# Residual chunks loaded six ahead, a halo tile per chunk, gate outputs over 24 places, next input tile loaded in the up stage

## The diff under test

Four things. The float32 residual chunks go to eight places (four `xft` tiles, the two `sgt` tiles, and two `xft` tiles again), so that six loads are issued at the head of a pass, now on GpSimd's queue, and two after the first chunks of mix; in the first pass only the loads that overwrite the identity and the halo scratch name those. The eight halo outputs have a place each. The outputs of F's gate rotate over 24 places (`apre` and 16 halves of `res`) in place of 8. The bf16 load of the input tile for the pass after next is issued in the up stage in place of ahead of mix.

```diff
-        u0h = [cvb[1][:, HL * i:HL * i + HL] for i in range(2)]
+        u0h = [cvb[1][:, HL * i:HL * i + HL] for i in range(8)]
+        ust = [(apre[:, k, :], ("apre", k)) for k in range(8)]
+        for k in range(16):
+            o = (k % 2) * (T // 2)
+            ust.append((res[:, k // 2, o:o + T // 2].bitcast(BF16), ("ust", k)))
...
-            stt(apre[:, j, :], sgt[r][:], 1.0, ps[bv][:, :], ALU.add, ALU.mult,
-                reads=[("ps", bv), ("sgt", r)], writes=[("apre", j)])
+            ub, uid = ust[rt("ust", 24)]
+            stt(ub, sgt[r][:], 1.0, ps[bv][:, :], ALU.add, ALU.mult,
+                reads=[("ps", bv), ("sgt", r)], writes=[uid])
...
-            ru = rt("u0h", 2)
+            ru = rt("u0h", 8)
...
+        xfb = xft + sgt + xft[:2]
+        xfid = [("xft", 0), ("xft", 1), ("xft", 2), ("xft", 3), ("sgt", 0), ("sgt", 1), ("xft", 0), ("xft", 1)]
+
         def xload(i, e_):
-            S.dma("act", xfsem[e_ % 4], xft[e_ % 4][:], xblk[i, :, e_, :], reads=[],
-                  writes=[("xft", e_ % 4)] + (["ident4", ("hsm", 0), ("hsm", 1)] if i == 0 else []))
+            S.dma("pool" if e_ < 6 else "act", xfsem[e_], xfb[e_][:], xblk[i, :, e_, :], reads=[],
+                  writes=[xfid[e_]] + ({0: ["ident4"], 1: [("hsm", 0), ("hsm", 1)]}.get(e_, []) if i == 0 else []))
...
-                if e_ + 4 < 8:
-                    xload(i, e_ + 4)
+                if e_ + 6 < 8:
+                    xload(i, e_ + 6)
...
-            for e_ in range(4):
+            for e_ in range(6):
                 xload(i, e_)
...
             stage_S3(i, M, s3_each)
-            if i + 2 < NPASS:
-                x_load(i + 2)
             stM = stC if last else stD
             stage_mix(i, M, R, stM)
...
             def up_each(f, i=i, last=last):
+                if f == 4 and i + 2 < NPASS:
+                    x_load(i + 2)
```

More of the change, by code:

```diff
@@ L180, in build_nc @@
         xhsem = S.new_sem("xh")
-        xfsem = [S.new_sem(f"xf{i}") for i in range(4)]
+        xfsem = [S.new_sem(f"xf{i}") for i in range(8)]
         osem = [S.new_sem(f"o{i}") for i in range(NTT)]
@@ L312, in F_gate @@
             act(sgt[r][:], ps[bgk][:, :], AF.Tanh, reads=[("ps", bgk)], writes=[("sgt", r)], scale=0.5)
-            stt(apre[:, j, :], sgt[r][:], 1.0, ps[bv][:, :], ALU.add, ALU.mult,
-                reads=[("ps", bv), ("sgt", r)], writes=[("apre", j)])
+            ub, uid = ust[rt("ust", 24)]
+            stt(ub, sgt[r][:], 1.0, ps[bv][:, :], ALU.add, ALU.mult,
+                reads=[("ps", bv), ("sgt", r)], writes=[uid])
             rel(bv, bgk)
-            S.dma("sp", udsem[i % 2][j], u0d[j, :, HL + i * T:HL + (i + 1) * T], apre[:, j, :],
-                  reads=[("apre", j)], writes=[("u0d", i % 2, j)])
+            S.dma("sp", udsem[i % 2][j], u0d[j, :, HL + i * T:HL + (i + 1) * T], ub,
+                  reads=[uid], writes=[("u0d", i % 2, j)])
         def F_mm(i, j, bv, bgk):
@@ L610, in stage_mix @@
                        reads=[("wsl", s)] + [(mid, kc) for kc in range(8)], writes=[("ps", b)])
-                rx = e_ % 4
-                stt(rbuf[:, e_, :], xft[rx][:], ALPHA, ps[b][:, :], ALU.mult, ALU.add,
-                    reads=[("xft", rx), ("ps", b)], writes=[(rid, e_)])
+                stt(rbuf[:, e_, :], xfb[e_][:], ALPHA, ps[b][:, :], ALU.mult, ALU.add,
+                    reads=[xfid[e_], ("ps", b)],
+                    writes=[(rid, e_)] + ([("ust", 2 * e_), ("ust", 2 * e_ + 1)] if i == 0 else []))
                 rel(b)
```

## What the kernel has to compute

```python
p = x @ w_in                              # B_a | C_a | v_a | val_b | gate_b | g_a | g_b
y_a = (b_a * conv3(c_a * v_a)) @ w_out_a
u = val_b * sigmoid(gate_b)
y_b = silu(layernorm(conv31(u) + bias)) @ w_out_b
mix = (sigmoid(g_a) * y_a + sigmoid(g_b) * y_b) @ w_o
x1 = layernorm(alpha * x + mix)
out = layernorm(alpha * x1 + relu(x1 @ w_up)**2 @ w_down)
```

## Baseline

| | |
|---|---|
| time, median of 3 runs | 2360.0 us (2352.53 to 2712.24) |
| the profiled execution | 2376.16 us |
| span of its slowest core (core 7), all cores | 2374.6 us (2337.7 to 2374.6) |
| TensorE busy | 2196.1 us (92%) |
| VectorE, ScalarE, GpSimd busy | 860.3, 904.7, 590.8 us |
| chain that ended last: matmuls, DMA | 77%, 14% |
| the largest DMA pieces of that chain | xft<-xblk 5%, u0d<-apre 3%, u0d<-cvb 2% |
| the first chunk of S1A in the third pass | 24 matmuls of 128x512 in 5.34 us |
| one load xft<-xblk, issue to landing | 6.2 us (median of 64) |
| one store u0d<-apre, issue to landing | 16.8 us (median of 64) |

### Profiler output for the unedited kernel

One profiled execution on the slowest core, in us unless ns is written; L12 is line 12 of the kernel. 1 busy time (PEld: TensorE's weight loads), 2 busy tenths in 40 slices (PEclk: granted clock), 3 DMA queues, 4 the chain that ended last, 5 costly groups with the idle time before them and its releaser, 6 DMA issues.

```text
span 2374.6 us, 33279 instructions; the slowest of 8 cores (2337.7 to 2374.6 us)
## 1 busy us (share of the span) xinstructions
PE 2196.1 (92%) x11568; PEld 969.5 (41%) x11568; DVE 860.3 (36%) x1199; ACT 904.7 (38%) x1422; POOL 590.8 (25%) x476
## 2 busy tenths in 40 slices
PE   7797696899996999899989999999979999999996
PEld 3343242344442444344434443444434444444342
DVE  2111152370335233542346134703371337224303
ACT  1111131256323633364335533563346234632541
POOL 1000030141426042413233133303340326031211
PEclk9899798999998999999999999999989999999887
DMA  9989857679896677654665457454755465345341
GB/s 150 133 129 143 178 149 160 178 174 207 197 208 179 179 176 240 196 169 153 188 194 163 159 180 213 143 170 160 209 157 171 142 208 178 141 163 175 111 156 70
DMA packets 110900, 400.69 MB, mean 169 GB/s; under 512 B 13712, under 2 KB 54928, under 8 KB 71824
## 3 DMA queue, kind: packets, MB, share of 16 engines
q1 hardware_dynamic: 84672, 306.21, 41.4%
q0 software_dynamic: 8784, 60.89, 17.9%
q10 hardware_dynamic: 17280, 31.46, 3.9%
HBM read 425.78 MB, written 58.79 MB: 204 GB/s over the span
## 4 chain that ended last, share of the span: by engine, by line
PE 77%; DMA 14%; DVE 4%; issue 2%; ACT 1%; POOL 1%; another core or an unknown queue 0%; DVEq 0%; ACTq 0%; SPq 0%; POOLq 0%
PE ps L268 72%; DMA xft<-xblk 5%; PE ps L419 5%; DMA u0d<-apre 3%; DMA u0d<-cvb 2%; DMA yblk<-tt 1%; DVE sgt L291 1%; DVE sumS L278 1%; DMA h<-wblk 1%; DMA wbf<-wsl 1%; POOL tt L278 1%; DMA wsl<-wblk 1%; DVE tt L278 0%; DVE sbf L278 0%
## 5 line engine op out<-in xcount | busy, mean ns | idle before, releaser
L268 PE MATMUL ps<-xbf,wsl 128*128 128x512 bf16 x2624 | 609.2, 385 | 4.4 <-DVE cvh L278 1.9
L268 PE MATMUL ps<-bx,wsl 128*128 128x512 bf16 x2560 | 581.5, 385 | 7.3 <-ACT bx L274 7.3
L268 PE MATMUL ps<-h,wsl 128*128 128x512 bf16 x2496 | 558.1, 387 | 3.0 <-DMA wsl<-wblk 2.2
L274 ACT ACTIVATE tA<-ps 128x512 f32<-128x512 f32 x448 | 264.9, 595 | 424.0 <-PE ps L268 400.4
L268 PEld LDWEIGHTS ps<-xbf,wsl 128*128 128x128 bf16 x2624 | 255.9, 99 | 329.2 <-issue 44.8
L268 PEld LDWEIGHTS ps<-bx,wsl 128*128 128x128 bf16 x2560 | 251.8, 99 | 323.9 <-issue 55.0
L268 PEld LDWEIGHTS ps<-h,wsl 128*128 128x128 bf16 x2496 | 247.6, 99 | 309.7 <-issue 53.9
L278 POOL TENSOR_TENSOR tt<-tt,rstd 128x512 f32<-128x512 f32 x178 | 242.6, 1363 | 102.2 <-ACT rstd L274 79.7
L268 PE MATMUL ps<-xbf,h 128*128 128x512 bf16 x1024 | 234.4, 391 | 29.7 <-DMA h<-wblk 17.4
L278 POOL TENSOR_TENSOR tt<-res,mu 128x512 f32<-128x512 f32 x112 | 156.2, 1395 | 420.1 <-DMA yblk<-tt 229.5
L278 POOL TENSOR_TENSOR tt<-u,mu 128x512 f32<-128x512 f32 x66 | 89.6, 1357 | 589.5 <-ACT mu L274 533.5
(11 more groups left out here) (62 smaller groups left out, 1177.8 us busy)
## 6 DMA issues: line engine op xcount, KB each, us to landing
wsl<-wbf SPq DMA_DIRECT2D x240, 1024.0 KB, 5.8
rep<-u0d SPq DMA_DIRECT2D x256, 135.0 KB, 4.0
wbf<-wblk POOLq DMA_DIRECT2D x24, 1024.0 KB, 25.8
xft<-xblk ACTq DMA_DIRECT2D x64, 256.0 KB, 6.2
wsl<-wblk POOLq DMA_DIRECT2D x16, 1024.0 KB, 12.7
yblk<-tt ACTq DMA_DIRECT2D x56, 256.0 KB, 7.0
xbf<-xblk POOLq DMA_DIRECT2D x13, 1024.0 KB, 13.8
u0d<-apre SPq DMA_DIRECT2D x64, 128.0 KB, 16.8
```

The costliest lines, as they stand in the source:

```text
L268: last = e.matmul(bank_ap, lhsT=l, rhs=r, start=(start and idx == 0), stop=(stop and idx == n - 1))
L274: S.op("act", lambda e: e.activation(out=out, in_=in_, func=func, bias=bias, scale=scale), reads=reads, writes=writes)
```

## A guess before measuring

TensorE was taken to set the time, the change winning back only its waits: 57 + 10 + 14 + 10 = 91 us, cut to 85 for weight waits, off 2360, giving 2275 us, range 2245 to 2315.

## Timing with the edit

Run time went down by 3.2%.

The kernel after takes 2279.01 us (median of 4 runs), beside 2356.27 us before: a ratio of 0.9677 (95% interval 0.9654 to 0.9701), or 76 us less by the ratio (the medians differ by 77). The ratio leaves out runs in which the cores of one die ran at a lower granted clock, as in the 2712 us run of before.

The account below looks back on a forecast made before the run.

Parts of the forecast that it names:

- the residual: TensorE's waits at the layer-norm sums, once a pass: residual chunks there earlier win 57 us, faster matmuls after stops 10.
- 57 at the stops: At the layer-norm sums, 57 us of TensorE's 65.4 us of waits go; some stays in the second pass.
- 10 of clock: Eight matmuls after each long stop take about 1.8 us instead of 3.53; six stops give about 10 us.
- the names: First pass: residual loads naming the same scratch wait for each other and hold up ScalarE; separate names win 14 us.
- the first stage: Halo and gate waits, 33.7 and 12.1 us: the wait moves to the first convolution, so only 10 us are won.
- allowance for weight waits: Loads moved into S3 and up cost some weight waits, so 85 us is taken off instead of 91.
- the second pass's stop: At the second pass's layer-norm sums, some of the 17.5 us stop stays, because late stores are also behind it.
- The way to no gain: Residual loads on GpSimd's queue delay weights, about 11 us a pass, ending at about 2360 us; within 2% 0.11.

## Review

### Why the prediction was right, and which of its terms were off

The main cause of the measured 76 us is that the 1 MB load of the next input tile no longer runs beside the residual loads of mix. Moved alone, with nothing else changed, it made the kernel 31.6 us faster (ratio 0.9866, 0.9835 to 0.9897); put back alone, in the kernel after, it cost 19 us. In the third pass, residual chunks that were asked for just as late as before landed in 4.5 to 6.7 us where they took 11.7 to 13.4, and TensorE's stop at the layer-norm sums there fell from 6.92 to 1.69 us. The other parts follow: separate scratch names alone 18 us, the first stage's extra places 14.6 us (by their undoing), and chunks loaded six ahead 9.4 us (by their undoing, and hardly clear of its interval). That is 74 of 76.

- **The time and the sum.** 2275 us was forecast and 2279 measured. The terms were 67 for the residual (57 at the stops and 10 of clock), 14 for the names and 10 for the first stage, 91 together, and 85 after an allowance for weight waits. Measured by the runs: 41 (31.6 and 9.4), 18 and 14.6. By the stages of the profiled executions the residual is worth about 51 (45 in five passes, 2 in the second, 4 in the first), the names 21 and the first stage 7 to 12. Either way the residual's term was too large, by 16 to 26 us, and the names' too small by 4 to 7. That the total missed by only 9 is in part luck: these errors and the allowance of 6 go against each other.
- **The residual, 67 us: the right stop, a mis-sized term.** The prediction gave two reasons in one sentence: chunks requested too late, and the tile's load beside them. It did not weigh them. The runs do: over the third to seventh pass, which the whole change shortens by 45 us, the tile's move alone wins 37.5 and six chunks ahead alone win 23; they overlap, since either removes the larger part of the same stop. With the tile's load back in its old place the two chunks still asked for in mix took 15.7 to 16.5 us to land, and a stop of 7.13 us stood in the third pass. The kernel before told this already: its seventh pass loads no tile, its chunks landed in 5.3 to 8.0 us, and its stop was 1.72 us.
- **Where the term was too large.** The stops themselves fell by what was counted, from 65.0 to 7.9 us in the mean of the cores, 57 us. What was off is their worth, in two passes. In the first, about half of the stop belonged to the names (9.1 to 4.7 us with the names alone). In the second, the stop fell from 16.3 to 7.5 us, but the pass became only 2.2 us shorter: on core 7 the waits for weights that are cast as they load rose from 2.2 to 10.6 us, all of it in that pass. It takes 259 to 266 us in every kernel that was run.
- **What is left of the second pass's stop.** The prediction left some of it, for late stores, and the trace agrees. The last two chunks are still asked for late, for another reason. Core 3 of the kernel after:

```profile
685.08 1.26 POOL L282 TENSOR_TENSOR tt<-res,mu 128x512 f32<-128x512 f32 x1 [21.42 <-DMA yblk<-tt]
...
687.84 0.81 ACT L278 ACTIVATE tt<-tt,pv_s 128x512 f32<-128x512 f32 x1 [14.99 <-POOL tt L282]
...
693.64 0.35 ACTq L101 DMA_DIRECT2D xft<-xblk  x1
...
698.48 0.69 DVE L295 SCALAR_TENSOR_TENSOR res<-xft,ps 128x512 f32<-128x512 f32 x1 [13.47 <-DMA xft<-xblk]
...
703.68 0.58 PE L272 MATMUL ps<-sbf,ones 128*128 128x512 bf16 x1 [10.60 <-DVE sbf L282]
```

  GpSimd waits 21.42 us for a store of the output to free its tile, ScalarE 14.99 us for GpSimd, and the last two residual chunks stand behind that in ScalarE's list. They land within 4.7 us of being asked for, but VectorE has by then waited 13.47 us, and TensorE stops for 10.60.
- **The clock.** Ten us were counted for six stops, because eight matmuls behind a stop took 3.53 us in place of about 1.8. In the five passes the stops sum to 39.6 us before and to 0.4 after, and the passes became 45 us shorter; the 6 us on top are of the size counted for the four long stops there (about 7). The granted clock, median of cores 0 to 3, went from 0.965 to 0.981.
- **The names, 14 us: right, somewhat small.** In the first pass each of four loads listed the same three scratch tiles as written, so each waited for the one before, and ScalarE spent 31.28 us issuing them; with the names apart, 4.74 us. That is worth 18 us, more than TensorE's wait of 13.9, and the stop at the end of the pass shrank with it.
- **The first stage, 10 us of 46: right (7 to 15 measured).** The halo's wait of 33.7 us moved to the first convolution, which now waits 32.9 us on the same core: its input is read back from late stores, in a stretch in which the DMA engines are 0.92 busy (0.95 before). The extra places did not make the slowest stores land sooner: on core 7 the slowest takes 88.0 us (51.9 before), and SyncE, which issues them, now stands up to 23.3 us in a single issue (at most 1.0 before). With the old places back, a 33.72 us stop returned and the kernel lost only 14.6.
- **The way to no gain did not come.** It was that residual loads on GpSimd's queue would delay weights by about 11 us a pass. Weight waits rose in the second pass alone, and with the same loads on ScalarE's queue the kernel took as long (ratio 0.9673 beside 0.9677). The Trainium skill, page "DMA: Bandwidth & Descriptors", section "Issuing engines are not separate DMA queues", says that DMAs from the scalar, sync and gpsimd engines run on the same 16 DMA engines and interleave. The runs agree: the queue made no difference that shows, while a large load on GpSimd's queue doubled the landing time of residual loads on ScalarE's.

What stays open: why the second pass does not get shorter. Its output stores and weight casts were not taken away, so that they bound it is read from the trace and was not tried.

### What to carry to other kernels

A late load has two cures, asking earlier and taking away what it shares the DMA engines with; before building the first, compare its landing time with a pass in which the large neighbour is absent (here 12.3 beside 7.2 us). When a wait is removed, look for the next instruction in that engine's order that needs the same data: the 33.7 us at the halo were there again, 32.9 us, two chunks later. When a request for data stands in an engine's list behind work that waits for another engine, it is late however many places there are: in the second pass the last two chunks were. And a scratch name listed with several loads chains them one behind the other.

### What the runs showed of the hardware

- 256 KB loads (the residual chunks) that run beside a 1 MB casting load on another queue landed in 11.7 to 13.4 us, and without it in 4.5 to 6.7: about double. In the kernel with the tile's load put back they took up to 16.5.
- ScalarE's first operation of S3 in the first pass needs a table load, and that stood 32.92 us behind four DMA issues on the same engine, though the issues themselves have durations of about 0.35 us: an engine that issues DMAs pays for their waits.
- A long stop of TensorE costs more than its length: eight matmuls behind a stop of 6.92 us took 3.53 us, and behind a finishing matmul without a wait seven took 1.67. The granted clock was 0.53 in those 3.53 us, near the lower of its two levels (1.2 and 2.4 GHz). Behind the stop of 1.69 us that was left with the tile's load alone moved it stayed at 1.00.
- More places for a tile that waits for its store did not make the slowest stores faster here: with 24 places in place of 8 the slowest landed after 88.0 us (51.9 before), and the wait showed in SyncE's issuing. Durations of single issues on core 7, before and after, in ns (least, median, most):

```profile
L101 SPq DMA_DIRECT2D u0d<-apre x64: 319/320/839, 26.3 to 310.9; - x64
```

```profile
L101 SPq DMA_DIRECT2D u0d<-res x40: 319/343/23303, 54.2 to 302.4; - x40
```
